# Modulation rows gathered in one PSUM bank per four sets, and a new order for the first queries and keys

**Profiler page.** The page is one execution under the profiler, slowest core; times in us unless marked ns, Lnnn a source line. Parts: engine busy times, 40 slices in busy tenths (PEclk is TensorE's granted clock), DMA queues, the critical chain, the costliest instruction groups (busy, mean ns, idle before and its releaser), DMA issues.

```text
span 2406.5 us, 27452 instructions
## 1 busy us (share of the span) xinstructions
PE 1940.7 (81%) x11164; PEld 1228.0 (51%) x11164; DVE 850.3 (35%) x1510; ACT 701.1 (29%) x1236; POOL 246.9 (10%) x227
## 2 busy tenths in 40 slices
PE   6999999889987655656656656566989999889999
PEld 4666777779962111111111111114848985667985
DVE  5343577785661000000000000004556633545643
ACT  4242356577431000000000000003345532354531
POOL 2100044445011000000000000001000000020000
PEclk8998899999999888887888787888979999999999
DMA  8633033344569999999999999995504554314553
GB/s 319 245 115 131 27 114 115 97 141 167 201 251 408 428 427 427 430 428 428 430 428 428 428 429 428 428 429 202 214 1 167 188 194 180 133 43 149 181 193 115
DMA packets 66003, 619.03 MB, mean 257 GB/s; under 512 B 8032, under 2 KB 16736, under 8 KB 21360
## 3 DMA queue, kind: packets, MB, share of 16 engines
q1 hardware_dynamic: 54304, 598.98, 61.8%
q10 hardware_dynamic: 9248, 10.49, 1.7%
q0 software_dynamic: 2352, 8.19, 1.0%
HBM read 616.52 MB, written 1.11 MB: 257 GB/s over the span
## 4 chain that ended last, share of the span: by engine, by line
PE 49%; DMA 36%; DVE 8%; ACT 4%; issue 2%; SPq 0%; ACTq 0%; DVEq 0%
DMA ring<-in_w_edown 18%; DMA ring<-in_w_eup 17%; PE bank L497 10%; PE bank L498 10%; PE bank L499 10%; PE bank L585 2%; PE bank L2527 2%; PE bank L2270 2%; DVE work L1820 2%; PE bank L2293 2%; PE bank L556 2%; PE bank L1170 1%; DMA ring<-in_w_ada 1%; PE bank L570 1%; PE bank L857 1%
## 5 line engine op out<-in xcount | busy, mean ns | idle before, releaser
L479 POOL TENSOR_TENSOR ring_parts<-ring,ring_parts 128x512 fp32r<-128x512 f32 x132 | 181.0, 1402 | 1248.8 <-ACT ring_parts L462 1248.8
L462 ACT CAST ring_parts<-ring 128x2048 fp32r<-128x2048 f32 (+2 forms) x137 | 253.0, 1849 | 162.8 <-DMA ring<-in_w_mlp_out 89.0
L2339 DVE TENSOR_TENSOR work<-bank,work 128x512 f32<-128x512 f32 x14 | 9.7, 692 | 802.3 <-PE bank L2270 802.3
L2270 PE MATMUL bank<-ring,work 128*32 128x512 f32 x1024 | 170.2, 799 | 137.3 <-DMA ring<-in_w_egate 74.2
L468 DVE TENSOR_TENSOR ring_parts<-ring,ring_parts 128x2048 fp32r<-128x2048 f32 (+1 forms) x99 | 224.6, 2273 | 139.5 <-ACT ring_parts L462 135.0
L2293 PE MATMUL bank<-ring,work 128*32 128x512 f32 x1024 | 167.8, 788 | 112.7 <-DMA ring<-in_w_edown 106.6
L497 PE MATMUL bank<-hT_hi,ring_parts 128*128 128x256 f32 (+1 forms) x576 | 199.7, 347 | 12.4 <-POOL ring_parts L479 8.0
L2270 PE MATMUL bank<-work 128*32 128x512 f32 x1024 | 147.3, 705 | 76.2 <-DMA work<-in_w_eup 63.9
L498 PE MATMUL bank<-hT_lo,ring_parts 128*128 128x256 f32 (+1 forms) x576 | 190.3, 330 | 0.0
L499 PE MATMUL bank<-hT_hi,ring_parts 128*128 128x256 f32 (+1 forms) x576 | 190.2, 330 | 0.0
L497 PE MATMUL bank<-hn_hi,ring_parts 128*128 128x256 f32 x640 | 184.2, 288 | 3.8 <-DVE hn_lo L686 3.8
(11 more groups left out here) (373 smaller groups left out, 3206.6 us busy)
## 6 DMA issues: line engine op xcount, KB each, us to landing
ring<-in_w_edown SPq DMA_DIRECT2D x64, 2048.0 KB, 26.2
work<-in_w_egate SPq DMA_DIRECT2D x32, 2048.0 KB, 25.9
ring<-in_w_egate SPq DMA_DIRECT2D x32, 2048.0 KB, 26.1
ring<-in_w_eup SPq DMA_DIRECT2D x32, 2048.0 KB, 26.3
work<-in_w_eup SPq DMA_DIRECT2D x32, 2048.0 KB, 25.9
ring<-in_w_mlp_in SPq DMA_DIRECT2D x32, 1024.0 KB, 4.9
ring<-in_w_mlp_out SPq DMA_DIRECT2D x32, 1024.0 KB, 4.8
ring<-in_w_ada SPq DMA_DIRECT2D x12, 2048.0 KB, 9.1
```

Source lines behind the costliest of these rows:

```text
L462: act.copy(halves_of(name, ring_parts)[1], halves_of(name, ring)[0]).then_inc(hi_made, 1)
L479: ins = pool.tensor_tensor(lo[:, c:c + PIECE], whole[:, c:c + PIECE], hi[:, c:c + PIECE], ALU.subtract)
L2270: last = pe.matmul(bank[which][32 * n:32 * n + 32, :], xg[:, e2, 2 * c + k2, :], w[:, k2, 512 * n:512 * n + 512], start=c == 0 and k2 == 0 ...
```

**Starting point.**

- time, median of 3 runs: 2407.07 us (2404.0 to 2408.18)
- time of the profiled execution: 2408.35 us
- its span: 2406.5 us
- PE busy: 1940.7 us (81% of the span)
- DVE busy: 850.3 us (35%)
- ACT busy: 701.1 us (29%)
- DMA, mean over the span: 257 GB/s
- chain that ended last: PE 49%, DMA 36%, DVE 8%, ACT 4%, issue 2%

**Task.**

```
m   = silu(c)     @ w_ada + b_ada        # 6 * 1024 columns
m_c = silu(c_ctx) @ w_ada + b_ada
h   = rms(x)   * gain * (1 + m.scale)   + m.shift      # 256 x 1024
h_c = rms(ctx) * gain * (1 + m_c.scale) + m_c.shift    # 256 x 1024
q       = rope(h @ w_q)
k, v    = rope([h; h_c] @ w_k), [h; h_c] @ w_v
na      = softmax(q k^T + bias) v          # 16 heads, in two halves of 8
... ssd branch, merge, w_out, experts (each with gate, up, down), then the second block (2 layers)
```

**Patch.** Modulation sets. Four sets now add into one bank, each with `sT` shifted by two columns, so that set `row` lands on partitions 2 row and 2 row + 1 of each quarter; the bank is copied once, and four matmuls with an eight-column `pick` turn 512 columns of all four sets together. 48 turning matmuls become 12. The second and third bank are turned inside the second attention, and `ada_rest_dve`, which makes what follows from them, runs behind that attention.

First queries. The three products of `q0` run product by product over all k-tiles for two groups at a time: hi\*hi as the high rows come, then the low weights, then the low rows (for the second two groups the last two are exchanged). VectorE makes the low half of chunk `q0_1`, which GpSimd made; ScalarE squares the context, which VectorE did.

First keys. The four groups of `k0` run for the input columns (256 wide), and then for the context columns, in place of 512 wide together.

```diff
             first_root(act, 0)
-            split_upper(act, "q0_0")
+            act.wait_ge(slot_full[CHUNK["q0_0"] % SLOTS], slot_count(CHUNK["q0_0"]))
+            hi, whole = halves_of("q0_0", ring_parts)[1], halves_of("q0_0", ring)[0]
+            act.copy(hi[:, 0:1024], whole[:, 0:1024]).then_inc(first_halves, 1)
+            act.copy(hi[:, 1024:2048], whole[:, 1024:2048]).then_inc(hi_made, 1)
             act.wait_ge(mul1_ready, 1)
             for k in range(KT):
                 act.wait_ge(x_taken, k // 2 + 1)
                 upper_rows(act, 0, k)
+            ctx_square(act, 0)
             split_upper(act, "q0_1")
-            first_root(act, 1)
+
+        def ctx_square(act, t):
+            act.wait_ge(ctx_in, 16)
+            act.activation(xn_c[:, t, :], ctx[:, t, :], ACT.Square, accum_out=small[:, 2 + t:3 + t]).then_inc(sq_done, 1)
 
...
-            ins.then_inc(first_lowered, 1)
-            pool.wait_ge(lo_made, 1)
-            split_lower_pool(pool, "q0_1")
+            ins.then_inc(first_halves, 1)
             for k in range(KT):
                 lower_rows(pool, 1, k, ctx_made)
             pool.wait_ge(x_made, KT)
 
-        def ada_set(pe, i, b):
+        def ada_set(pe, i, b, row=0):
 
             wait_chunk(pe, f"ada{i}")
             w = slot(f"ada{i}")
+            left = 2 * (ADA_SET - 1 - row)
             for k in range(KT):
                 j = k % 4
-                last = pe.matmul(b[32 * j:32 * j + 32, :], sT[:, k, :], w[:, k, :], start=k < 4, stop=k >= 4, tile_position=(0, 32 * j))
+                last = pe.matmul(b[32 * j:32 * j + 32, :], sT[:, k, left:left + 32], w[:, k, :], start=k < 4 and row == 0, stop=k >= 4,
+                                 tile_position=(0, 32 * j), skip_group_check=True)
             return last
 
-        def ada_turn(pe, blocks, rows, b):
-
-            for i in blocks:
-                last = pe.matmul(b[:, 2 * i:2 * i + 2], rows[:, i // 4, (i % 4) * P:(i % 4 + 1) * P], pick[:, :], start=True, stop=True)
+        def ada_turn(pe, rows, b, at):
+
+            for i in range(4):
+                c = at + 2 * ADA_SET * i
+                last = pe.matmul(b[:, c:c + 2 * ADA_SET], rows[:, i * P:(i + 1) * P], pick[:, :], start=True, stop=True)
             return last
+
+        def turned_cols(b, at, i):
+
+            return b[:, at:at + 8 * ADA_SET].rearrange("p (b j i) -> p i b j", b=4, i=2)[:, i]
+
+        def by_block(v):
+            return v.rearrange("p (j b) -> p b j", b=4)
 
         def ada_pe(pe):
             pe.wait_ge(sT_ready, 1)
-            ada_set(pe, 0, bank[0]).then_inc(ada_ready, 1)
+            ada_set(pe, 0, bank[0], 0).then_inc(ada_ready, 1)
             pe.wait_ge(first_in, 32)
             pe.wait_ge(xn_done, TT)
             for g in range(4):
                 if g == 3:
                     pe.wait_ge(x_taken, 1)
                 turn_rows(pe, xn_x, g, bank[5 + g % 3])
...
+            for i in range(1, ADA_FIRST):
+                ada_set(pe, i, bank[0], i).then_inc(ada_ready, 1)
+            pe.wait_ge(ada_copied, 1)
+            ada_turn(pe, ada_rows, bank[4], 0).then_inc(ada_cols, 1)
...
-            for i in range(1, ADA_FIRST):
-                ada_copy(i)
+            dve.wait_ge(ada_ready, ADA_FIRST)
+            dve.tensor_copy(ada_rows, bank[0][:, :]).then_inc(ada_copied, 1)
+            lo, hi = halves_of("q0_0", ring_parts)
+            dve.wait_ge(first_halves, 1)
+            dve.tensor_tensor(lo[:, 0:1024], halves_of("q0_0", ring)[0][:, 0:1024], hi[:, 0:1024], ALU.subtract).then_inc(lo_made, 1)
             dve.wait_ge(pcol_in, 16)
-            dve.wait_ge(ada_cols, ADA_FIRST)
+            dve.wait_ge(ada_cols, 1)
             n = 4 * ADA_FIRST
-            cols = bank[4][:, 0:2 * n].rearrange("p (b i) -> p i b", i=2)
-            link(dve.tensor_tensor(mod[:, 0:n], cols[:, 0, :], pc("b_ada", 0, n), ALU.add))
+            link(dve.tensor_tensor(by_block(mod[:, 0:n]), turned_cols(bank[4], 0, 0), by_block(pc("b_ada", 0, n)), ALU.add))
             dve.scalar_tensor_tensor(mul1[:, 0, :], mod[:, 8:16], 1.0, pc("pre_mix", 0, 8), ALU.add, ALU.mult).then_inc(mul1_ready, 1)
-            lo, hi = halves_of("q0_0", ring_parts)
-            dve.wait_ge(hi_made, 1)
-            dve.tensor_tensor(lo[:, 0:1024], halves_of("q0_0", ring)[0][:, 0:1024], hi[:, 0:1024], ALU.subtract).then_inc(lo_made, 1)
             dve.wait_ge(mul1_ready, 1)
             dve.wait_ge(x_taken, 4)
             for k in range(KT + 1):
@@ -915,26 +922,28 @@
                     whole_rows(dve, 0, k)
                 if k:
                     lower_rows(dve, 0, k - 1, x_made)
-            link(dve.tensor_tensor(modc[:, :], cols[:, 1, :], pc("b_ada", 0, n), ALU.add))
+            link(dve.tensor_tensor(by_block(modc[:, :]), turned_cols(bank[4], 0, 1), by_block(pc("b_ada", 0, n)), ALU.add))
             dve.scalar_tensor_tensor(mul1[:, 1, :], modc[:, 8:16], 1.0, pc("pre_mix", 0, 8), ALU.add, ALU.mult).then_inc(mul1_ready, 1)
...
+            split_lower(dve, "q0_1")
...
         def ada_rest_pe(pe):
 
-            pe.wait_ge(gemm_freed, GROUP["ada11"] + 1)
-            ada_turn(pe, range(4 * (12 - ADA_FIRST)), ada_more, bank[7]).then_inc(ada_cols, 1)
+            pe.wait_ge(ada_copied, 3)
+            pe.wait_ge(att_biased, NA[1].sets + NA[1].units)
+            for h in range(2):
+                last = ada_turn(pe, ada_more[:, h, :], bank[7], 8 * ADA_SET * h)
+            last.then_inc(ada_cols, 1)
...
+        def turn_ctx(pe, first):
+            pe.wait_ge(xn_done, 2 * TT)
+            for g in (first, first + 1):
+                if g >= 2:
+                    pe.wait_ge(ctx_taken, g - 1)
+                turn_rows(pe, xn_c, g, bank[6 + g % 2])
+
+        def first_queries(pe):
+
+            x = [t[:, :, 0:L] for t in hT]
+
+            def add(w, b, k, i, first=False, last=False):
+                return pe.matmul(bank[b][:, 0:L], w[:, k, b % 2 * P:b % 2 * P + P], x[i][:, k, :], start=first, stop=last,
+                                 skip_group_check=True)
+
+            def parts(name):
+                lo, hi = (v.rearrange("p (t n) -> p t n", t=KT) for v in halves_of(name, ring_parts))
+                return hi, lo
+
+            hi, lo = parts("q0_0")
+            pe.wait_ge(hi_made, SPLIT.index("q0_0") + 1)
+            for k in range(KT):
+                pe.wait_ge(upper_made, k + 1)
+                for b in (0, 1):
+                    add(hi, b, k, 0, first=k == 0)
+            pe.wait_ge(lo_made, SPLIT.index("q0_0") + 1)
+            for k in range(KT):
+                if k == KT // 2:
+                    pe.wait_ge(first_halves, 2)
+                for b in (0, 1):
+                    add(lo, b, k, 0)
+            for k in range(KT):
+                pe.wait_ge(x_made, k + 1)
+                for b in (0, 1):
+                    last = add(hi, b, k, 1, last=k == KT - 1)
+                    if k == KT - 1:
+                        last.then_inc(gemm_ready, 1)
+            hi, lo = parts("q0_1")
+            pe.wait_ge(hi_made, SPLIT.index("q0_1") + 1)
+            for k in range(KT):
+                for b in (2, 3):
+                    add(hi, b, k, 0, first=k == 0)
+            pe.wait_ge(tables_in, 16 * N_TABLES)
+            pe.wait_ge(mul1_ready, 2)
+            rope_pe(pe, GROUP["q0"], "swap16")
+            for k in range(KT):
+                for b in (2, 3):
+                    add(hi, b, k, 1)
+            rope_pe(pe, GROUP["q0"] + 1, "swap16")
+            pe.wait_ge(lo_made, SPLIT.index("q0_1") + 1)
+            for k in range(KT):
+                for b in (2, 3):
+                    last = add(lo, b, k, 0, last=k == KT - 1)
+                    if k == KT - 1:
+                        last.then_inc(gemm_ready, 1)
+
+        def first_keys(pe):
+
+            def part(b, t0):
+                w = split_chunk(pe, f"k0_{b // 2}")
+                c = b % 2 * P
+                n = GROUP["k0"] + b
+                pe.wait_ge(gemm_freed, n - 3)
+                for k in range(KT):
+                    if t0 and b == 0:
+                        pe.wait_ge(ctx_made, k + 1)
+                    last = product3(pe, bank[n % 4][:, t0:t0 + L], [v[:, k, c:c + P] for v in w], [v[:, k, t0:t0 + L] for v in hT],
+                                    k == 0, k == KT - 1)
+                return last
+
+            part(0, 0)
+            rope_pe(pe, GROUP["q0"] + 2, "swap16")
+            turn_ctx(pe, 2)
+            part(1, 0)
+            rope_pe(pe, GROUP["q0"] + 3, "swap16")
+            part(2, 0)
+            part(3, 0)
+            for b in range(4):
+                part(b, L).then_inc(gemm_ready, 1)
+                if b:
+                    rope_pe(pe, GROUP["k0"] + b - 1, "swap16")
+
         def na_proj_pe(pe, hf):
             def ada_sets(t):
...
+                if (t, hf) == ("k", 0):
+                    pe.wait_ge(ctx_taken, 4)
+                for i in ADA_AFTER[f"{t}{hf}"]:
```

(108 more changed lines are left out.)

**After the run.** The edit hardly moved the run time (-0.2%).

The kernel after took 2402.52 us (median of 20 runs, 2397.51 to 2411.3), the kernel before 2407.51 us (median of 20, 2404.0 to 2416.07): ratio 0.998, 95% interval 0.9972 to 0.9987. That is 5.0 us less, where 12.2 were forecast, and just above the stated range of 2388 to 2402 us.

A forecast was written before the change was run, and what follows sets the result against it. The prediction took TensorE and what feeds it, not bandwidth, as the bound at both places. Its terms, -13.2 + 1.5 - 0.5 = -12.2 us, led from 2407.1 to 2394.9, predicted as 2395 us, range 2388 to 2402.

The forecast's parts named there:

- The turning at the end of the second half: End of the second half's projections, before attention: TensorE's turning and VectorE's work leave the gap, 13.2 us less.
- its price on the way back: Inside and behind the second attention: eight turning matmuls (2.8 us) and VectorE's work (1.9 us) return, charged 1.5 us.
- An earlier start of the queries: Start: first product 2.7 us earlier, the 2.06 us wait before 47.09 gone, some slow clock saved; about 5 us.
- The wait for the second key chunk: First keys: its low part stands on VectorE behind the fourth queries' rotation; TensorE idles some 3.5 us.
- The wait behind it: After the first keys: key slots released later, so the first values may wait another 0 to 2 us.
- The clock: Start: some slow clock saved within the about 5 us; drops at the keys' and values' waits not in the sum.
- the way to the other side: Keys' and values' waits each drop the clock, grow to some 15 us, attention's tail lengthens: 2412 us; slower, chance 0.02.

**Why the time came out at less than half of the forecast gain.**

Forecast were 12.2 us less, 2395 us; measured were 5.0 us less, 2402.52 against 2407.51. The change saves 14.5 us between the first and the second attention, where modulation rows were turned, and loses 7.0 us ahead of the first, in the first projections. In the traces -7.6 us at the second attention became -6.6 by the second block.

**Main cause.** The new start put two long waits and two stretches of low clock on TensorE, 3.64 + 4.16 + 3.3 = 11.1 us where 4.5 were forecast, and the first attention began 7.0 us later instead of 0.5 earlier.

The first wait: with the keys computed for the input columns first, TensorE needs the low part of the second key chunk after two short groups, but VectorE makes it behind the rotation of the fourth queries, which waits for the second of those groups. TensorE idled 3.64 us at 58 us, then ran at a granted clock of 0.58 for 4 us.

The second: ScalarE stood before the cast of a value chunk that had not landed, with a finished key group to be copied behind it. In the kernel before it stood there as long (7.52 us against 7.32), but TensorE had 11.7 us of key products left when that chunk was asked for; now it had 6.6, idled 4.16 us, and ran at 0.60 for another 4 us.

Shown by two moves. With the making of that low part, one subtraction of 2.28 us, ahead of two rotations the first attention began at 107.23 instead of 118.24 us, and the kernel took 2395.96 us, 12.2 less than before. With the copies of all four key groups ahead of the cast instead, the second wait shrank to 1.43 us, the first attention began at 114.14, and the kernel took 2398.94 us, 9.2 less than before. With both it began at 106.62, and the kernel took 2391.59 us, 16.6 less than before.

**The turning at the end of the second half: right, its price on the way back put too high.** Forecast: 13.2 us leave the gap before the second attention, 1.5 us come back. With only the modulation sets changed, and the first queries and keys in the old order, the stretch between the attentions was 13.2 us shorter and the one behind it, to the first `z` weights, 0.2 us longer, and the kernel took 2394.88 us against 2408.17 before. In the kernel after, the two were 14.5 us shorter and 1.8 us longer (64.80 against 62.96). The extra 1.3 us lie between the first attention and the second half's first value weights (49.68 against 50.98 us). They and the extra 1.6 us behind the second attention come in every kernel with the new start and cancel: from the first attention to the `z` weights it is 166.84 us in the kernel after and 166.53 with only the modulation sets changed. The last 17 us of the first attention ran at a granted clock of 1.00, against 0.94 and 0.85 before, but whether that is the cause of the 1.3 us was not settled. A turning matmul cost 0.23 us inside the attention at a granted clock of 1.00, not the 0.35 taken from a stretch where it was 0.62.

**An earlier start of the queries: right in size, partly by luck.** Forecast: 5 us from 2.7 at the first product, the wait of 2.06 us before the context's turning, and some clock. The first key product came 7.24 us earlier, with half of the context's turning (1.03 us) and two rotations (0.43 each) still to do: 5.4 us. The first product gave 2.15 us (35.01 to 32.86), not 2.7. Two terms were not forecast: a wait of 1.19 us before the first rotation (at 44.34 us in the kernel before) went as well, and one of 1.37 us before the first key product, for the low part of its chunk, came.

**The wait for the second key chunk: right.** Forecast 3.5 us, measured 3.64, and for the reason given.

**The wait behind it: the step that failed.** It was put as "the first values may wait: another 0 to 2 us". It was 4.16 us. The forecast asked when the value chunk would be split for TensorE's value products, and not what else stood behind that split in ScalarE's program, which were the copies of the third and fourth key group; nor how little key work, 6.6 us, would be left to cover the load. With those copies ahead of it, the wait was 1.43 us, within the forecast. With the order unchanged but the chunk landing in 4.8 us instead of 8.1, it was 0.9 us.

**The clock: the second term that failed, put at nothing.** The prediction had drops of the granted clock only as the way to the other side. Each of the two idle stretches brought one, (1 - 0.58) x 4 = 1.7 and (1 - 0.60) x 4 = 1.6 us. Waits of 1.37 us before the first key product and of 1.43 us where the copies went first brought none (clock 1.00 from 48 to 60 us, and 1.00 from 88 to 112).

**Not in the sum: narrower products.** The first keys are 192 products of 256 columns, which start 0.12 us apart, in place of 96 of 512, 0.227 us apart at the same clock (5.22 us for 23 of them): 23.0 against 21.8 us, so 1.2 us.

The start, added up: -5.4 earlier, +3.64 and +4.16 waits, +3.3 clock, +1.2 narrower products make +6.9 us, against +6.96 measured. The forecast had -5, +3.5 and +1, which is -0.5. So the start came out 7.5 us worse than forecast and the modulation sets 1.0 us better (12.7 against 11.7); at the `z` weights the trace is 5.7 us ahead, and the medians of whole runs differ by 5.0. The sum rests on one trace of each kernel, so its closeness at the start is in part chance.

**What to carry to other kernels.**

When an order is changed on one engine so that it needs its operands sooner, go through the other engines' programs in order and write down for each operand what stands ahead of it; where the thing ahead waits in turn for the engine that was sped up, the gain is lost there. Then do the same for what stands behind each wait for a transfer: a copy that frees a bank should not be queued behind a cast of data that has not landed. Such a wait may cost nothing as long as TensorE has enough other work (here 11.7 us), and come onto its path when a new order leaves less (6.6 us). And charge an idle stretch of TensorE with the low clock behind it: here 3.64 us cost 5.3, and 4.16 cost 5.8, while 1.37 and 1.43 cost no more than themselves.

**What the runs showed of the hardware that was not expected.**

The first 1 MB value chunk took 8.1 us to land (issued 74.87, cast from 82.97) where five 256 KB loads of the attention bias had been issued from 72.51 on. So it did in three other kernels in which those loads were issued first: 8.3 us in the kernel before (bias loads from 64.89, chunk 68.72 to 77.02), 8.4 with only the modulation sets changed (65.21, and 68.92 to 77.30), and 8.4 with the copies of the key groups ahead of the cast (72.77, and 75.14 to 83.49). It took 4.8 us (68.77 to 73.59) where the bias loads were issued from 69.65 on, just behind it. With the second key chunk's low part made first, that is where most of the second wait went. That the bias loads took the difference was not tested by itself.

The clock in the first attention differs between kernels that run the same code there: it was granted 0.79 and 0.84 in its first 19 us and then 1.00 in the kernel after, 0.91 to 0.94 and then 0.85 in the kernel before, and 1.00 throughout where the low part of the second key chunk was made first. Yet in that last kernel the attention was hardly shorter than in the kernel after: from its first product to the second half's first value weights it took 49.36 us there (107.23 to 156.59), 49.68 in the kernel after and 50.98 before.
